# A two-block transformer kernel: small edits to the order of VectorE, ScalarE and GpSimd work

### What does this kernel compute?

```python
for l in range(DEPTH):                                   # DEPTH = 2
    h = _rmsnorm(x, norm_g[l])
    (u_a, v_a, z_a, c_q, c_kv, k_r, z_b, q_c, k_c, v_c, g_c, z_c, gate_logits) = _split_cols(h @ w_in[l])
    y_a = _spatial_gating(u_a, v_a, z_a, ...)            # gelu, layernorm, masked 128x128 mix
    y_b = _mla(c_q, c_kv, k_r, z_b, ...)                 # low-rank attention, 8 heads, RoPE
    y_c = _gla(q_c, k_c, v_c, g_c, z_c, ...)             # log_sigmoid(g_lr @ w_gu + b_gu), chunks of 64
    gates = sigmoid(gate_logits + b_gate[l])
    merged = sum(gates[i] * (y_i @ w_branch[l, i]) for i in range(3))
    x = x + merged @ w_out[l]
```

### What does the change do?

In the two layers:

- The key and query multiplication is one instruction over both halves instead of two, with one low part behind it; the low part left out is made up behind the rotation (`weights_lo(2)` becomes 3). The low part ahead of the layernorm's gain moves behind the next multiplication.
- The gate's bias has a tile of its own (`bgu`) and its own product with a row of ones; the two ACT copies of ones go.
- ACT does `gates(3)` ahead of the copies of the transposed queries and keys; the copy of the transposed spatial weights moves from ACT to DVE, ahead of the states.
- The output products of lines 778 and 785 are issued head by head.
- In the branches, five low parts stand ahead of the first two sums instead of four, and one instead of two behind them; in the second branch two low parts follow the four sums, and one stays between.

In the second block:

- The two chunks ahead of the sum into x go behind it (`lo_until(2)` and `hi_until(2)` removed).
- ACT copies `p2(1)` out behind four transposes instead of two.
- The normed keys follow the norms at once, and two low parts instead of none stand between them and the first decay differences.
- The multiplication of the gate `z2` by the norm weights moves from DVE to POOL.
- POOL builds the level masks behind the second block's constants. The window mask is made once, 128x64, and added to the bias by two additions of 128x1536.
- The products of `gw` are issued half by half.

The diff, cut to its core:

```diff
@@ tensor @@
-                    m = mm(b[:, t * 256:(t + 1) * 256], glrT[0:GRANK + 1, t * P:(t + 1) * P], wgu[0:GRANK + 1, :], start=True, stop=True)
+                    mm(b[:, t * 256:(t + 1) * 256], glrT[0:GRANK, t * P:(t + 1) * P], wgu[0:GRANK, :], start=True, stop=False)
+                    m = mm(b[:, t * 256:(t + 1) * 256], ones[0:1, :], bgu[0:1, :], start=False, stop=True)
...
-                pe.wait_ge(ev("sgw_ready"), l + 1)
+                copied(pe, ("sgT", l))
...
-                    for p in range(3):
-                        for z in range(2):
+                    for z in range(2):
+                        for p in range(3):
@@ vector @@
-                for t in range(T):
-                    q2 = qk2[:, 2 * MH * t:2 * MH * (t + 1), :]
-                    v(V.tensor_tensor(q2, q2, bc(rout[:, 2 * MH * t:2 * MH * (t + 1)], 2, MQK), ALU.mult))
-                    weights_lo(1)
+                v(V.tensor_tensor(qk2, qk2, bc(rout[:, :], 2, MQK), ALU.mult))
+                weights_lo(1)
...
-                weights_lo(2)
+                weights_lo(3)
...
-                weights_lo(1)
                 vb = proj[:, :, COL_V:COL_V + 512]
...
-                weights_lo(1)
+                weights_lo(2)
                 weights_lo(4)
...
+                n = ("sgT", l)
+                b = full(dve, n).rearrange("p (g n) -> p g n", g=4)
+                v(V.tensor_copy(sgwT[:, :, :], b))
+                v(V.memset(sgwT[CH:P, :, 0:CH], 0.0), free(n))
                 copied(dve, ("gdec", l))
...
-                copied(dve, ("sgT", l))
-                v(V.memset(sgwT[CH:P, :, 0:CH], 0.0), "sgw_ready")
...
                 gates(5)
-                weights_lo(4)
+                weights_lo(2)
+                weights_lo(3)
...
-                        if i < 2 and q % 2:
-                            weights_lo(((2, 0), (1, 1))[i][q // 2])
+                        if i < 2 and q == 2 * i + 1:
+                            weights_lo(1)
                     if i == 0:
                         low_branch(2)
-                    weights_lo((3, 1, 0)[i])
+                    weights_lo((3, 2, 0)[i])
...
-            lo_until(2)
             residual_sum(2, ("wo", DEPTH - 1), 0)
...
             key_norms()
+            lo_until(28)
             decay_differences(0)
-            lo_until(27)
-            normed_keys()
             lo_until(29)
             decay_differences(1)
...
-            dve.wait_ge(ev("w_ready"), 1)
-            v(V.tensor_tensor(z2, z2, bc(gd_w, 1, T), ALU.mult))
             window_maxima(0)
@@ scalar @@
-                for t in range(T):
-                    a(AC(glrT[0:32, t * P:(t + 1) * P], ones[0:32, :], ACT.Copy))
...
+                gates(3)
                 for t in range(T):
                     copy_out(("gqkT", l, t), gl_qkT[:, :, t * P:(t + 1) * P], BANK, shape=4)
-                copy_out(("sgT", l), sgwT[:, :, :], BANK, shape=4)
-                gates(3)
...
-            hi_until(2)
             residual_hi(("wo", DEPTH - 1), R_MIX, 0)
...
-            p2(1)
             copy_out(("gT", 0, 1), gd[:, 0, 384:768], 384)
             copy_out(("gT", 1, 1), gd[:, 1, 384:768], 384)
+            p2(1)
@@ gpsimd @@
             layer_vectors(0)
-            levels()
...
+            g(G.memset(na_mask, 0.0))
+            for r in range(2):
+                lo, hi = na_mask[64 * r:64 * r + 64, 0:48], na_mask[64 * r:64 * r + 64, 16:64]
+                g(G.affine_select(out=lo, in_=lo, compare_op=ALU.is_ge, fill=NEG, base=8 - 63, pattern=[[1, 48]], channel_multiplier=1))
...
+            levels()
             pool.wait_ge(ev("second_in"), 16 * N_SECOND_DMA)
-            for r in range(2):
-                a3 = na_raw[64 * r:64 * r + 64, :, :, :].rearrange("p t h (a b) -> p (t h a) b", b=GW)
...
+            for t in range(T):
+                a3 = na_raw[:, t, :, :].rearrange("p h (a b) -> p (h a) b", b=GW)
+                g(G.tensor_tensor(a3, a3, bc(na_mask, 1, 24), ALU.add), "bias_ready" if t else "pool")
+            pool.wait_ge(ev("gate_ready2"), 1)
+            pool.wait_ge(ev("w_ready"), 1)
+            z2 = proj2[:, :, K_GDZ:K_GDZ + 384]
+            g(G.tensor_tensor(z2, z2, bc(gd_w, 1, T), ALU.mult), "gate_made")
```

25 lines of the change are left out of this document (11 added, 14 removed).

### Where does the old version spend its time?

How to read it: one execution, slowest core, us unless ns; L and a number is a source line. 1 busy time by engine, 2 the same in 40 slices (tenths; PEclk the granted TensorE clock), 3 DMA queues, 4 the chain that set the end, 5 groups by cost and what they waited for, 6 DMA issues and landing times.

```text
span 1117.2 us, 22400 instructions
## 1 busy us (share of the span) xinstructions
PE 1047.5 (94%) x9253; PEld 966.1 (86%) x9253; DVE 796.0 (71%) x1233; ACT 594.1 (53%) x822; POOL 80.6 (7%) x176
## 2 busy tenths in 40 slices
PE   6999999999999999998979999889989899999996
PEld 6878999999878899998979999868889789999885
DVE  6869677887877785788799787855677648465445
ACT  5675585354765566543647665133335437666332
POOL 8500000010000000051140000000000000000000
PEclk9999999999999999999999999898999999999999
DMA  8645553474655544476555440000344435565552
GB/s 295 176 133 149 148 149 100 135 250 156 190 150 159 146 133 115 131 202 208 151 151 155 116 133 23 22 21 21 114 152 151 132 101 183 172 187 188 189 189 74
DMA packets 72213, 160.61 MB, mean 144 GB/s; under 512 B 6853, under 2 KB 13184, under 8 KB 72112
## 3 DMA queue, kind: packets, MB, share of 16 engines
q1 hardware_dynamic: 68960, 150.59, 43.9%
q0 software_dynamic: 2832, 8.06, 2.6%
q10 hardware_dynamic: 320, 0.53, 0.1%
HBM read 158.11 MB, written 1.05 MB: 142 GB/s over the span
## 4 chain that ended last, share of the span: by engine, by line
PE 66%; DVE 22%; ACT 6%; issue 4%; DMA 2%; DVEq 0%; ACTq 0%; SPq 0%
PE psum L456 18%; PE psum L458 17%; PE psum L457 17%; DVE ring_lo L1269 5%; PE psum L830 4%; ACT ring_hi L2220 2%; DVE arena L1610 1%; DVE arena L1608 1%; PE psum L714 1%; PE psum L683 1%; PE psum L661 1%; DMA ring<-in_w_branch 1%; DVE arena L1646 1%; DVE arena_r L1325 1%; ACT proj L2238 1%
## 5 line engine op out<-in xcount | busy, mean ns | idle before, releaser
L1269 DVE TENSOR_TENSOR ring_lo<-ring,ring_hi 128x1024 fp32r<-128x1024 f32 (+4 forms) x288 | 347.4, 1225 | 209.3 <-ACT ring_hi L2220 205.0
L2220 ACT ACTIVATE ring_hi<-ring 128x1024 fp32r<-128x1024 f32 (+4 forms) x288 | 296.9, 1046 | 293.7 <-PE psum L458 274.2
L456 PE MATMUL psum<-hT,ring_hi 128*128 128x256 f32 x904 | 258.5, 286 | 10.2 <-DVE ring_lo L1269 3.9
L458 PE MATMUL psum<-hT,ring_lo 128*128 128x256 f32 x904 | 255.6, 283 | 0.0
L457 PE MATMUL psum<-hT,ring_hi 128*128 128x256 f32 x904 | 255.2, 282 | 0.0
L456 PEld LDWEIGHTS psum<-hT,ring_hi 128*128 128x128 f32 x904 | 172.2, 191 | 13.7 <-issue 10.5
L456 PE MATMUL psum<-ring_hi,hT 128*128 128x512 f32 (+3 forms) x480 | 169.9, 354 | 12.4 <-DVE ring_lo L1269 6.7
L457 PEld LDWEIGHTS psum<-hT,ring_hi 128*128 128x128 f32 x904 | 172.3, 191 | 0.0
L458 PEld LDWEIGHTS psum<-hT,ring_lo 128*128 128x128 f32 x904 | 172.3, 191 | 0.0
L457 PE MATMUL psum<-ring_lo,hT 128*128 128x512 f32 (+3 forms) x480 | 164.7, 343 | 0.0
L458 PE MATMUL psum<-ring_hi,hT 128*128 128x512 f32 (+3 forms) x480 | 164.6, 343 | 0.0
(11 more groups left out here) (438 smaller groups left out, 1401.3 us busy)
## 6 DMA issues: line engine op xcount, KB each, us to landing
ring<-in_w_in SPq DMA_DIRECT2D x96, 512.0 KB, 3.5
ring<-in_w_ff SPq DMA_DIRECT2D x64, 512.0 KB, 3.5
ring<-in_w_branch SPq DMA_DIRECT2D x24, 512.0 KB, 4.2
ring<-in_w_out SPq DMA_DIRECT2D x24, 512.0 KB, 3.6
ring<-in_w_in SPq DMA_DIRECT2D x16, 520.0 KB, 3.6
ring<-in_w_xkv SPq DMA_DIRECT2D x16, 512.0 KB, 3.7
ring<-in_w_in SPq DMA_DIRECT2D x12, 384.0 KB, 3.3
ring<-in_w_in SPq DMA_DIRECT2D x8, 528.0 KB, 3.6
```

The lines of the kernel that those rows point to most:

```text
L456: mm(b, lhs[0], rhs[0], start=start, stop=False, **how)
L458: return mm(b, lhs[1], rhs[0], start=False, stop=stop, **how)
L1269: V.tensor_tensor(chunk_view(ring_lo, RAW, c), chunk_view(ring, RAW, c), plain(chunk_view(ring_hi, RING_HI, c)), ALU.subtract).then_inc(ev ...
L2220: AC(chunk_view(ring_hi, RING_HI, c), chunk_view(ring, RAW, c), ACT.Copy).then_inc(ev("whi_ready"), 1)
```

### How fast was the old version?

| what | value |
|---|---|
| median of 3 runs | 1118.97 us (1116.89 to 1122.23) |
| the profiled execution | 1118.97 us |
| its span in the trace | 1117.2 us |
| PE busy | 1047.5 us (94%), 9253 instructions |
| DVE busy | 796.0 us (71%) |
| ACT busy | 594.1 us (53%) |
| POOL busy | 80.6 us (7%) |
| DMA | 160.61 MB, mean 144 GB/s |

### What was predicted before the run?

The prediction took PE, busy for 94% of the span, as the bound, with DVE setting the pace in the low-rank slots. Layers 9.0, second block's start 0, additions 6.5, key norms 2.0, clock 1.3: 18.8 from 1118.97, 1138 us, range 1126 to 1147.

### Faster or slower?

The edit cost 2.5% of the run time.

The changed kernel takes 1147.03 us (median of 4 runs, 1146.76 to 1147.7), the kernel before 1118.09 in the same conditions: a ratio of 1.0249, with a 95% interval of 1.0232 to 1.0267. It is slower by 28.9 us. Forecast were 19, and 1138 us; the result lies on the upper bound of the range, 1147.

The account below looks back on a forecast made before the run.

Parts of the forecast that it names:

- Keys and queries: Both layers: the merged multiplication makes each chunk's low part come one place later; +1.9 us a layer, +3.8 together.
- Third branch: Both layers: scores start later behind ACT's gates and DVE's spatial-weight copy; +0.65 in layer 0, +0.97 in layer 1, +1.6 together.
- Branches: Both layers: sums or low parts moved back make PE wait longer; +2.0 in layer 0, +1.4 in layer 1, +3.4 together.
- Start of the second block: PE idles 5.8 us more at its later start but regains later waits of 4.12 and 2.81; net 0.
- Additions: Two POOL additions of 3.3 us each, within 590 to 605, hold DVE and delay PE at the second convolution gate; +6.5.
- Key norms: Second block: normed keys and two low parts ahead of the first decay differences make these and PE 2.0 us later.
- `z2` and `p2(1)`: Second block: the gate multiplication on POOL and ACT's copy behind two more copies are hidden from PE; 0 each.
- Clock: After new idle stretches near 552 and 610 some products run at the lower clock level; +1.3 us.
- that of the cheap additions: Rival: POOL's additions cost DVE little, 0 to +3 us, giving 1126 to 1131, 1130 as a figure; chance 0.18.
- that of the held level masks: Rival: POOL's 48 small selects hold DVE in 563 to 594, 12 us less 2 absorbed, giving 1148; chance 0.06.
- That of absorbed layers: Rival: PE's slack in the layers cuts their 9.0 us to 1 or so, giving 1128 or 1129; chance 0.08.
- Faster: Rival: only relief at the second block's start counts, its 4.12 and 2.81 waits going whole, giving 1112; chance 0.03.

Follow-up runs that it names:

- second run: The changed kernel measured once more with nothing altered, as a control: 1149.42 us, ratio 1.0275.
- the kernel with late additions: Kernel before, with level masks behind the second block's constants and the window mask as two additions held until VectorE's running maxima: 1108.06 us, ratio 0.9906.

### Why was the prediction right, and where it was wrong?

The direction and most places held: slower, by PE waiting for moved steps and for VectorE held by the additions. The size, 19 us, was a third too small, and the result reached the upper bound of the range, which had been set for dearer additions and not for what came. By its steps:

- *Keys and queries, +3.8*: +2.4. The step was right (the merged multiplication took 3.35, forecast 3.5, and the chunk behind it came late: 1.48 at 85.58), but waits behind took 0.6 a layer more back than forecast. The forecast named the chunk of 98.02 as the late one, with nearly 3 us; the lateness came in two pieces, one slot earlier.
- *Gate bias, +0.2*: 0 within the reading, as its cover held.
- *Third branch, +1.6*: +1.7. Right, 0.97 at the scores in each layer.
- *Branches, +3.4*: +8.4 (11.2 in the second run), a term mis-sized. What was worked out for layer 0 held: the wait for the bank made the difference grow by 3.1 (forecast 2.5 to 3), and the 1.07 behind it went. For layer 1 it did not: the wait at the second branch is 2.57, not 4.8, since PE had already lost as much at the first branch, which waits just as in layer 0 (2.58). Missed as well were the low part of layer 0's second branch (0.90) and the products behind the two long waits, which run 1.5 us longer each. In the second branch no low part is left between the sums; all three stand behind them, as the lists show.
- *Start of the second block, 0*: -0.6, but the reason was only half right, and the small sum was in part luck. The late start was priced well (5.8, and PE waits 5.85), and the 4.12 went. But the prediction let the late start be given back by waits that shrink. The runs show two terms that simply add: the late start costs 7.4 (1136.3 with it taken back), and the selects' leaving gives 8.0 (the offset of the kernel with late additions goes from -0.9 to -8.9 there). Each could be had without the other.
- *Additions, +6.5*: +6.0 of idle time, 3.6 us each by the trace, forecast 3.3, held in the place named, 607. Another 2.6 us came at the lower clock.
- *Key norms, +2.0*: +6.9 (5.4 in the second run). This term failed. The kind of path was right: PE waits for a bank that decay differences free. But the price was read from the second decay differences, as two low parts. The bank that counts is freed by the first ones, and these moved behind the normed keys (3.7) and two low parts (2.4), 6.1 us back. PE's wait for it is 5.75, and 2.8 us of slow products follow (1.4 in the second run).
- *`z2` and `p2(1)`, 0*: with the other small parts 3.6 us, by the kernel that has only these, of which scatter can be a good part. A hold of VectorE by the multiplication of 1.83 did occur (forecast near 645, found at 670), and PE did not wait for it.
- *Clock, +1.3*: 10.9 at least. This term failed in size most. It was taken as a share of a mean over 100 us; each new long wait has a price of its own of 1 to 3 us, and 2.5 us came without one. That is the larger part of what the forecast lacked.
- *Start of the kernel, 0*: -0.9. That this comes from the level masks' leaving isn't shown: over the first 60 us the traces of kernels without them there lie between -0.9 and +0.7 against before, and those with them between -0.7 and +1.0.

Of the rivals, that of the cheap additions fell (3.6 us each, 6.2 lost), that of the held level masks too: between 589 and 607 VectorE's offset stays at 11.0 while POOL builds them. That of absorbed layers fell: the layers cost 12.5 us, more than the 9.0 forecast. "Faster" came true in another kernel: the relief at the squares exists (1108.06 us), once the first chunks are left ahead of the sum into x and the additions go to a place where VectorE's inputs come from PSUM.

### What carries over to other kernels?

When a low part, a copy or any other step that another engine waits for is moved in a hand-written list, list everything that now stands ahead of it, for each of them, and not only for the step that the edit names. Price an idle time of the matrix engine at its length plus what the next products lose at the lower clock, read from waits in the trace; here that was 1 to 3 us, and the same wait cost 2.8 in one run and 1.4 in the next. Where a row's name for what ended a wait had long been done, look for the sequencer's own wait. Work of GpSimd that reads SBUF belongs beside VectorE instructions that take their operands from PSUM; a single wait put in front of it was worth 6 us here, and with the cheaper form 10.
